# Hybrid Mamba-2 and attention layer on eight cores: the exps of the decay, a table load and a weighting in another order in the far steps

**Profiler page.** One profiled execution on the slowest core, in us unless ns is written; L12 is line 12 of the kernel. 1 busy time (PEld: TensorE's weight loads), 2 busy tenths in 40 slices (PEclk: granted clock), 3 DMA queues, 4 the chain that ended last, 5 costly groups with the idle time before them and its releaser, 6 DMA issues.

```text
span 1643.5 us, 53418 instructions; the slowest of 8 cores (1630.0 to 1643.5 us)
## 1 busy us (share of the span) xinstructions
PE 1469.5 (89%) x15728; PEld 1004.0 (61%) x15728; DVE 1245.4 (76%) x2986; ACT 1143.0 (70%) x2593; POOL 678.7 (41%) x848
## 2 busy tenths in 40 slices
PE   3688888899999999999999856999999999999996
PEld 2577776777778778777787733444444444444443
DVE  5476675448888888888888765788887888888874
ACT  4466666548888888888887763666666666666664
POOL 5110011001322222322223133677777777777775
PEclk8799999999999999999999967999999999999997
DMA  9699999337999999999997899577667777778763
GB/s 251 155 199 266 271 279 242 80 86 156 207 210 219 211 209 217 212 207 213 204 198 167 214 241 257 146 175 179 182 169 167 182 182 176 178 175 183 174 164 103
DMA packets 493110, 316.64 MB, mean 193 GB/s; under 512 B 417664, under 2 KB 430304, under 8 KB 492128
## 3 DMA queue, kind: packets, MB, share of 16 engines
q1 hardware_dynamic: 492832, 313.22, 81.4%
HBM read 139.60 MB, written 72.88 MB: 129 GB/s over the span
## 4 chain that ended last, share of the span: by engine, by line
PE 57%; issue 11%; DVE 11%; DMA 7%; ACT 6%; SPq 6%; POOL 2%; DVEq 1%; ACTq 0%; POOLq 0%
PE PJ L615 21%; PE PJ L1692 8%; PE PJ L1710 6%; PE QP L780 4%; PE QP L1751 3%; DMA xf<-x 3%; DVE Lt L1906 2%; SPq L480 2%; PE PX L686 2%; PE PX L802 2%; PE QP L686 2%; PE PJ L686 2%; PE QP L1738 2%; DVE y L1944 1%; DVE CBm L1896 1%
## 5 line engine op out<-in xcount | busy, mean ns | idle before, releaser
L615 PE MATMUL PJ<-hT,w_sb 128*128 128x256 bf16 x4128 | 499.6, 276 | 26.0 <-DVE w_sb L1074 12.4
L615 PEld LDWEIGHTS PJ<-hT,w_sb 128*128 128x128 bf16 x4128 | 400.1, 99 | 93.2 <-issue 35.9
L956 ACT ACTIVATE P<-LG,nm 128x384 bf16<-128x384 f32 (+1 forms) x512 | 305.9, 599 | 57.0 <-DVE nm L1224 48.0
L1224 DVE CUSTOM_DVE_ANT_0 LG<-QP,biasQ_sb,nsk 128x384 f32<-128x384 f32 (+1 forms) x512 | 288.0, 610 | 41.1 <-PE QP L780 40.0
L1692 PE MATMUL PJ<-wzg,hTc 128*128 128x512 bf16 x1024 | 247.8, 386 | 1.2 <-DMA hTc<-hTs 1.2
L1710 PE MATMUL PJ<-wo,catT 128*128 128x512 bf16 x1024 | 243.4, 382 | 1.8 <-DMA catT<-catbf 1.6
L1906 DVE SCALAR_TENSOR_TENSOR Lt<-QP,CBm 128x512 bf16<-128x512 f32 x256 | 175.9, 687 | 59.6 <-ACT QP L1815 50.7
L1692 PEld LDWEIGHTS PJ<-wzg,hTc 128*128 128x128 bf16 x1024 | 98.8, 99 | 118.3 <-issue 14.8
L1710 PEld LDWEIGHTS PJ<-wo,catT 128*128 128x128 bf16 x1024 | 98.9, 98 | 115.3 <-issue 6.3
L1815 ACT ACTIVATE QP<-QP 128x512 f32<-128x512 f32 x256 | 148.9, 582 | 16.5 <-PE QP L1751 16.3
L1435 POOL TENSOR_TENSOR rsx<-rsx,cf 128x2 f32<-128x2 f32 x32 | 22.9, 716 | 288.5 <-DVE rsx L1097 275.5
(11 more groups left out here) (168 smaller groups left out, 2971.2 us busy)
## 6 DMA issues: line engine op xcount, KB each, us to landing
xf<-x SPq DMA_DIRECT2D x60, 512.0 KB, 4.9
stg<-w_in SPq DMA_DIRECT2D x34, 512.0 KB, 7.5
xr<-x SPq DMA_DIRECT2D x32, 512.0 KB, 5.4
os<-ob SPq DMA_DIRECT2D x31, 512.0 KB, 3.6
oc<-os SPq DMA_DIRECT2D x31, 512.0 KB, 5.5
out<-fin SPq DMA_DIRECT2D x31, 512.0 KB, 3.3
xbcs<-xbcT SPq DMA_DIRECT2D x32, 384.0 KB, 3.8
xbc<-xbcs SPq DMA_DIRECT2D x32, 384.0 KB, 4.6
```

What stands on the lines that cost most here:

```text
L615: m = pe.matmul(out[:, c * 256:(c + 1) * 256].rearrange("p (a b) -> p a b", a=2), w_sb[:, kc, col + c * 128:col + (c + 1) * 128], hT[t % 3 ...
L956: ac.activation(P4[g % 3][:, (q % 2) * 2 + par, c0:384], LG[q % 5][:, par, c0:384], AF.Exp, scale=-1.0, bias=nm[m % 2][:, h:h + 1], accum_ ...
L1224: dv.tensor_tensor_reduce(out=LG[q % 5][:, par, c0:384], in0=QK[2 * (q % 2) + par][:, c0:384], in1=biasQ[:, h, c0:384], scale=-1.0, scalar ...
```

**Old kernel.**

| what | us |
|---|---|
| three runs | 1643.91, 1648.88, 1731.99 (median 1648.88) |
| the profiled execution, its own time | 1644.58 |
| its span on the slowest core | 1643.5 |
| TensorE, VectorE, ScalarE, GpSimd busy in the span | 1469.5, 1245.4, 1143.0, 678.7 |
| spans of the 8 cores | 1630.0 to 1643.5 |

**Task.**

```python
h = rms_norm(x, norm_in_g)
z, xbc, dt_raw, q, k, v, ga = split(h @ w_in)
xbc = silu(depthwise_conv5(xbc) + conv_b)          # xs, B, C
dt = softplus(dt_raw + dt_bias)                    # two directions
a = dt * A;  cs = cumsum(a) in chunks of 128
decay_states = exp(cs[-1] - cs)
states = einsum('bcsgn,bghcs,bcsghp->cbghpn', B, decay_states, xs * dt)
carry = exp(cs[-1]) * carry + states               # over the chunks
y_ssd = gated_norm(y_fwd + y_bwd + d_skip * xs, silu(z))
y_attn = gated_norm(windowed_gqa(q, k, v), silu(ga))
out = rms_norm(x + concat(y_ssd, y_attn) @ w_out)  # x (4, 8192, 1024)
```

**Modification.** In a far step ScalarE computes the exps of the decay (`ac_dec`) not at the end of step t but in step t + 1, behind the copy of x4 and ahead of softplus; both sums of squares come behind softplus, and the load of silu's table follows the scaling of the norm directly. VectorE multiplies dt by that exp (`dv_dec`) one step later as well, and weights the second tile of x (`dv_XX(c, 0)`) ahead of dt's products (`dv_a`) and not behind them. The last far step hands its exps and its multiplication to slot 1 of step NF - 1 = 15.

```diff
@@ ac_step_1
         ac_hbf(2, 1)
-        ac_dec(1)
         ac_sumsq(3, 0)
         ac_sumsq(3, 1)
         ac_table(AF.Silu)
         ac_silus(1)
 
     def ac_far_step(t):
+        ac_xp(t, 4)
+        ac_dec(t - 1)
+        ac_softplus(t)
         ac_sumsq(t + 2, 0)
-        ac_xp(t, 4)
-        ac_softplus(t)
         ac_sumsq(t + 2, 1)
         ac_xp(t, 1)
         ac_hbf(t + 2, 0)
         ac_hbf(t + 2, 1)
-        ac_dec(t)
         ac_table(AF.Silu)
         ac_silus(t)
@@ ac_backward
+                if t == NF - 1 and s == 1:
+                    ac_dec(t - 1)
@@ dv_far_step
         dv_xp(t, 0)
+        if c >= 0:
+            dv_XX(c, 0)
+        dv_dec(t - 1)
         dv_a(t)
         dv_var(t + 2)
-        if c >= 0:
-            dv_XX(c, 0)
         if c >= 0:
             dv_Smul(c)
...
         dv_xp(t, 3)
-        dv_dec(t)
@@ dv_step_1
         dv_xp(1, 3)
-        dv_dec(1)
```

**After the run.** New time over old: 0.9974, so close to no change.

The changed kernel takes 1643.03 us in the median of 20 runs, the kernel before, timed beside it, 1647.88 us. The ratio is 0.9974, with a 95% interval of 0.9964 to 0.9984: 4.3 us less. The time lies in the forecast range and the sign is right, but the gain is less than half of the 11 us forecast. (Medians include some runs in which the cores of a die ran at a lower clock; the ratios leave those out.)

The account below looks back on a forecast made before the run. The prediction took TensorE to bound the far steps; waits of 9.8 us for silus and 6.5 us for the weighting sum to 16.3 us. Two thirds, 11 us, off 1646.4 gave 1635.5 us, range 1625 to 1647 us.

Parts of the forecast that it names:

- the forecast range: The whole kernel's time after the change was expected between 1625 and 1647 us.
- the 11 us forecast: Gain expected for the whole kernel: two thirds of an upper bound of 16.3 us, giving 1635.5 us.
- TensorE bounds the far steps: Far steps: TensorE is busy 41.56 of 51 us, VectorE and ScalarE about 33, so removed TensorE waits shorten the kernel.
- The 16.3 us of waits: Upper bound of the gain in the far steps: 9.8 us of waits for silus plus 6.5 us for x's second weighting.
- The state products wait for the second weighting of x: Far steps: 6.5 us in 5 waits; the weighting could start behind x0's copy, 2.9 us sooner.
- The first silu starts 1.5 us sooner: Far steps, ScalarE: with the exps moved, the table load falls into idle time and silu starts about 1.5 us sooner.
- The 9.8 us of waits for silus: Far steps: the last convolutions of a step wait for ScalarE's silus, 9.8 us in 9 waits.
- Two thirds of 16.3 us: Far steps: 11 us gain expected, as full DMA engines (share 1.12) return part as waits for x, Bt or weights.

**Why the prediction was right in sign and wrong in size.**

**The main cause of the outcome.** The change is 4.3 us faster and not 11 because in far steps 6 to 13 the waits it removed came back in full as waits for B. The product that forms the state has two operands: x, weighted on VectorE, and B, transposed by the DMA engines. In these steps TensorE's waits for the weighting and for the silus fell from 11.7 to 0.9 us, its wait for B rose from 2.5 to 14.0 us (mean of 8 cores, 137 to 283 us), and the eight steps took 144.1 us against 143.9. Before, the weighting ended 9.5 us into a step and B had landed at 8.9. After, the weighting ended at 6.6, but B landed at 10.3, so the product began at 10.3 us, where it had begun at 10.2. That the place of B's transposes in the queue was the cause is shown by one edit: issued ahead of the four weight stores, all bytes kept, B landed at 7.7 us, the same kernel gave 13.5 us on the kernel before (ratio 0.9918), and the eight steps took 135.0 us.

B is not all that the forecast lacked. With its transposes issued first in both kernels the change was worth about 8 us and not 11 (ratio 0.9950, uncertain by 4.6 us), and 5.9 us of waits for the silus were left of 8.5.

What the change did gain lies in step 2, from 19.5 to 16.4 us, where x4's copy had stood behind a sum of squares that waited for its x. With only that copy and softplus moved ahead, in the kernel before, the step took 17.2 us, but the whole kernel gained nothing (ratio 0.9998).

- *TensorE bounds the far steps, and its waits that go come off the end.* It held as to the place. From the start of attention to the end the kernels take nearly the same time (1270.4 us before, 1272.4 after, 1268.4 with B first, worked out from the mean starts of the first query-key and the last output product), so the differences are made in the far steps. The 16.3 us of waits were read from 120 us on; over all thirteen far steps that were changed they are 18.7 us before and 4.8 after (mean of 8 cores), so most of them did go, and did not come off the end.
- *The state products wait for the second weighting of x, which can start 2.9 us sooner.* It was right on VectorE and failed at the product: the wait for the weighting, 4.7 us in steps 6 to 13, went to 0, and the weighting ended 2.9 us sooner. But of the product's two operands B was not there either. Before, its wait was mostly hidden behind the weighting.
- *The first silu starts 1.5 us sooner.* This step failed. It took the exps out of the chain and left the rest where it was. But the change also put both sums of squares behind the exps and softplus, and VectorE's step of the norm behind the second weighting. In the two undisturbed steps compared the norm's scaling came 2.4 us later and the silu only 0.27 us sooner. With the first sum of squares at the head again and VectorE's step of the norm ahead of its operations on dt, the first silu came at 12.3 us of the step and not 14.0, and steps 3 to 5 took 15.9 us each and not 16.4. The 9.8 us of waits for silus were thus hardly removed; in steps 6 to 13 they were mostly hidden behind the wait for B, and came back with B first.
- *Two thirds of 16.3 us, since full DMA engines take a part back as waits for x, B or weights.* That B would be among these waits was right, the size was wrong: in steps 6 to 13, where the weight loads are, all came back. The reason was half right. With the loads cut to a quarter the kernel before did fall by 12 us, so the traffic does lengthen the steps. But full engines did not forbid shorter ones, as the same bytes in another order went through in steps of 16.9 us.
- *What was left out of the sum.* The late x behind x4's copy. By the step lengths it brought most of the measured gain, so that even the part of the forecast that came true came by a way that it had not counted; to that extent the right sign was luck.

The Trainium skill says of this, in "DMA: Bandwidth & Descriptors", section "Queues, rings and completion order", that each DMA engine takes the descriptors of a ring in their order. The traces agree as far as they go: everything is issued from SyncE, the transposes of B behind the stores were issued 3.3 us into a step (at 227.08 us) and ahead of them 2.1 us into it (at 223.73), and moving them ahead took the wait from 15.2 to 1.7 us on that core, core 5. How much of it was SyncE's issue time and how much waiting behind data in the rings was not separated.

**What to carry to other kernels.**

Before a wait is counted as gain, look at the other operands of the same instruction: the profile names only the one that came last, and the next may be close behind. Where the DMA engines are busy, put the small transfer that TensorE needs next ahead of large stores whose end nothing waits for soon; here that was worth more than the change itself. When an operation is moved to empty a gap, follow each operation that moves with it down to the first instruction behind the gap, as the gap may only move ahead.

**What the runs showed of the hardware.**

GpSimd's power on 128x2 values takes more than twice as long beside one of VectorE's multiplications. The same operation, 12 times in 70 to 283 us, min/median/max ns, in the kernel before, where it ran beside the weighting of x (one input in PSUM):

```profile
L1435 POOL TENSOR_TENSOR rsx<-rsx,cf x12: 688/688/691, 82.2 to 277.7; 128x2 f32<-128x2 f32 x12
```

In the kernel after, beside the multiplication of Sst (line 1206, both inputs in SBUF, 1.23 us):

```profile
L1437 POOL TENSOR_TENSOR rsx<-rsx,cf x12: 1282/1631/1632, 79.7 to 271.3; 128x2 f32<-128x2 f32 x12
```

With the norm early, beside dt's short operations, it is back:

```profile
L1437 POOL TENSOR_TENSOR rsx<-rsx,cf x12: 688/690/692, 81.2 to 272.8; 128x2 f32<-128x2 f32 x12
```

The Trainium skill names such a contention in "GPSIMD Engine Reference", section "Key points": GpSimd shares its SBUF interfaces with VectorE and contends, among others, with VectorE's instructions that have two SBUF inputs. The rows agree in which long neighbour slows it, here by 0.94 us in the median on the chain of the norm. On all 8 cores and in all 12 steps the power ended 0.55 us behind the multiplication's end, whether 1.08 us of the multiplication (power 1.63 us) or 0.74 us (power 1.28 us) lay beside it. But dt's short operations of 0.23 us have both inputs in SBUF too, and beside them the power took no longer. Spans on GpSimd are rough in this profile, but ScalarE's next instruction moved with them: the scaling began 0.15 us behind the power's end with either length (112.21 and 112.36, 109.30 and 109.45 us).
